# A hybrid decoder layer on eight cores: the input projections rebuilt by column blocks

**Trace summary.** The page is one execution under the profiler, slowest core; times in us unless marked ns, Lnnn a source line. Parts: engine busy times, 40 slices in busy tenths (PEclk is TensorE's granted clock), DMA queues, the critical chain, the costliest instruction groups (busy, mean ns, idle before and its releaser), DMA issues.

```text
span 199.4 us, 1935 instructions; the slowest of 8 cores (192.5 to 199.4 us)
## 1 busy us (share of the span) xinstructions
PE 169.2 (85%) x766; PEld 98.1 (49%) x766; DVE 65.5 (33%) x109; ACT 57.4 (29%) x89; POOL 24.9 (12%) x48
## 2 busy tenths in 40 slices
PE   7589999946499999999999996998998998666451
PEld 7487888411378786766888443332333332112010
DVE  0138742000686699968279213000000000000021
ACT  2249443103534256582962201002002002010010
POOL 1101737950600000000000110000000000000001
PEclk9969999996669999999999999999999999999965
DMA  4999992099996051469999999999999999999801
GB/s 150 232 339 347 343 311 101 10 261 304 309 345 247 0 214 23 187 223 258 316 333 342 332 355 342 350 342 345 347 347 348 343 345 343 353 301 309 267 8 53
DMA packets 8424, 52.97 MB, mean 266 GB/s; under 512 B 1120, under 2 KB 1248, under 8 KB 2528
## 3 DMA queue, kind: packets, MB, share of 16 engines
q1 hardware_dynamic: 7728, 51.51, 78.3%
q0 software_dynamic: 320, 1.05, 1.5%
q10 hardware_dynamic: 368, 0.29, 0.5%
HBM read 52.58 MB, written 0.26 MB: 265 GB/s over the span
## 4 chain that ended last, share of the span: by engine, by line
PE 38%; issue 37%; DMA 9%; DVE 8%; ACT 6%; SPq 0%; POOLq 0%; POOL 0%; DVEq 0%; ACTq 0%
PE ps L352 8%; PE ps L354 8%; PE ps L353 8%; PE ps L367 6%; DMA raw<-w_stream_dram 5%; DMA gain<-norm_g_dram 4%; DVE hidden L873 2%; PE ps L376 2%; ACT w_hi L626 2%; DVE w_lo L801 2%; PE ps L446 2%; PE ps L445 2%; DVE gate_i L872 1%; PE ps L468 1%; PE ps L495 1%
## 5 line engine op out<-in xcount | busy, mean ns | idle before, releaser
L367 PE MATMUL ps<-raw,f 128*64 128x512 f32 x128 | 30.3, 611 | 10.2 <-DMA raw<-w_stream_dram 8.1
L367 PE MATMUL ps<-raw,h_gained 128*64 128x512 f32 x128 | 28.2, 594 | 0.8 <-DVE h_gained L991 0.8
L294 POOL TENSOR_TENSOR rstd<-mean_sq,minus_half 128x1 f32<-128x1 f32 x8 | 6.2, 775 | 139.8 <-DVE mean_sq L998 78.0
L1003 DVE TENSOR_TENSOR y<-ps,h 128x512 f32<-128x512 f32 x1 | 0.7, 693 | 68.6 <-PE ps L367 68.6
L367 PEld LDWEIGHTS ps<-raw,f 128*64 128x64 f32 x128 | 8.4, 136 | 28.9 <-issue 12.5
L352 PE MATMUL ps<-w_hi,u 128*128 128x512 f32 x48 | 20.2, 421 | 0.1
L801 DVE TENSOR_TENSOR w_lo<-raw,w_hi 128x1024 fp32r<-128x1024 f32 (+1 forms) x8 | 14.1, 1775 | 17.5 <-ACT w_hi L626 17.5
L353 PE MATMUL ps<-w_lo,u 128*128 128x512 f32 x48 | 19.0, 396 | 0.0
L354 PE MATMUL ps<-w_hi,u 128*128 128x512 f32 x48 | 19.0, 395 | 0.0
L367 PEld LDWEIGHTS ps<-raw,h_gained 128*64 128x64 f32 x128 | 9.0, 137 | 18.2 <-issue 16.6
L352 PE MATMUL ps<-u,w_hi 128*128 128x512 f32 x32 | 14.2, 443 | 4.5 <-DVE w_lo L801 4.5
(11 more groups left out here) (122 smaller groups left out, 191.7 us busy)
## 6 DMA issues: line engine op xcount, KB each, us to landing
raw<-w_stream_dram SPq DMA_DIRECT2D x46, 1024.0 KB, 18.2
xs<-x_rows_dram SPq DMA_DIRECT2D x4, 512.0 KB, 13.4
gain<-norm_g_dram SPq DMA_DIRECT2D x1, 512.0 KB, 8.2
gate_w<-gate_w_dram POOLq DMA_DIRECT2D x1, 512.0 KB, 6.8
mask<-pad_mask_dram POOLq DMA_DIRECT2D x1, 256.0 KB, 6.4
xo<-x_own_dram SPq DMA_DIRECT2D x1, 256.0 KB, 17.7
final_gain<-final_g_dram SPq DMA_DIRECT2D x2, 128.0 KB, 29.4
bias<-bias_table_dram POOLq DMA_DIRECT2D x1, 192.0 KB, 6.4
```

The costliest lines, as they stand in the source:

```text
L294: pool.tensor_tensor(rstd[0:rows, col:col + 1], mean_sq[0:rows, col:col + 1], minus_half[0:rows, :], ALU.pow)\
L367: ins = pe.matmul(dst[e * OWN:(e + 1) * OWN, :], act, raw[raw_slot(n)][:, cols], start=first, stop=last)
```

**Old kernel.**

| | us |
|---|---|
| median of 3 runs | 203.53 (201.25 to 206.13) |
| the profiled execution | 201.49 |
| its span, slowest core (core 0) | 199.4 |
| spans of the eight cores | 192.5 to 199.4 |
| TensorE busy | 169.2 |
| VectorE, ScalarE, GpSimd busy | 65.5, 57.4, 24.9 |
| bytes moved by DMA | 52.97 MB |

**Task.**

```python
u = rms_norm(h, norm1_g[l])
z = u @ w_in[l]
q, k, v, xl, gl = jnp.split(z, splits, axis=-1)          # 512 columns each
attn = dilated_attention(q, k, v).reshape(B, S, ATTN_WIDTH)   # q and k with partial rope
lru = rg_lru_branch(xl, gl, conv_w[l], conv_b[l], w_rgate[l], b_rgate[l], w_igate[l], b_igate[l], lru_lambda[l])
mixed = jnp.concatenate([rms_norm(attn, attn_out_g[l]), rms_norm(lru, lru_out_g[l])], axis=-1)
h = h + mixed @ w_out[l]
u = rms_norm(h, norm2_g[l])
f = jnp.square(jax.nn.relu(u @ w_mlp_up[l]))
h = h + f @ w_mlp_down[l]
return rms_norm(h, final_g)
```

**Patch.** The reference and the values computed stay the same up to rounding. What is done differently:

- x comes in eight blocks of 128 columns (256 KB each, 2 KB per partition) instead of four row tiles. TensorE turns the raw block, four transposes, as soon as it is there. The gain becomes a value per partition, kept in `params`, applied by ScalarE and VectorE when they split the turned block. The row scale is applied later, on the results: by ScalarE's evacuation for keys, values and own rows; for XL by VectorE with a row vector spread over the partitions by a matmul of ones with four diagonal tiles.
- The order of projections is XL, own panels, K, V. The loop over the 128-row blocks of the weights is outermost: each block (512 columns) is split on its own into a ring of four, and used for all its four channel blocks (XL) or three row tiles (K, V) at once, in as many PSUM banks. XL's blocks are loaded by transfers of 256 KB in turns with x.
- Slots: 20 for raw units, XL, Q, K, V in slots of their own (0 to 9). Output units reuse slots 0 to 3. MLP units go to slots 4, 5, 6, 7, 8, then those in the place of `u` (freed by pairs of V blocks), 9, those in the place of the recurrence's tiles (freed by `y_done`), the ring, and 0 to 3.
- The small tables move from GpSimd's queue to SP's, between the weights.
- Convolution, gates, scores and the rest keep their operations, and are put at other places in the lists. Gates have two pairs of banks, scores four banks. The square roots now come before the exponentials on ScalarE. The sums and the output of the recurrent branch come ahead of the weighted values.
- The filler matmuls are 10, ahead of the first turn.

Of the diff, the new lines of the parts that matter (a line of three dots stands for what is left out, removed lines among it).

Slots and loads:

```diff
+RING = 4
...
 def raw_slot(n):
...
+        return n
     if n < UNIT_MLP:
...
+        return n - UNIT_OUT
     return MLP_SLOTS[(n - UNIT_MLP) % len(MLP_SLOTS)]
...
+            def load_x(kb):
+                sp.dma_start(xs[:, kb, :, :], x_blocks[kb]).then_inc(x_in[kb], 16)
+            def load_block(kb):
+                cols = slice((kb % 4) * COLS, (kb % 4 + 1) * COLS)
+                sp.dma_start(raw[raw_slot(kb // 4)][:, cols], w_stream[kb // 4, :, cols]).then_inc(block_in[kb], 16)
             def load_unit(n):
                 slot, before = raw_slot(n), raw_previous(n)
                 if before in SPLIT_UNITS:
...
+                    sp.wait_ge(lo_done, 4 * (SPLIT_UNITS.index(before) + 1))
                 elif before is not None:
                     wait_used(sp, before)
...
+                elif RAW_COLUMNS <= slot < RAW_LRU:
...
+                    sp.wait_ge(block_used, BLOCK_V + 2 * (slot - RAW_COLUMNS) + 2)
+                elif RAW_LRU <= slot < RAW_RING:
+                    sp.wait_ge(y_done, CB)
...
+                    sp.wait_ge(block_used, BLOCKS)
+                sp.dma_start(raw[slot][:, :], w_stream[n]).then_inc(raw_in[slot], 16)
+            load_x(0)
+            load_block(0)
+            load_x(1)
+            load_block(1)
+            load_x(2)
+            load_x(3)
+            load_block(2)
+            load_x(4)
+            load_x(5)
+            load_block(3)
+            load_x(6)
+            load_x(7)
+            for kb in range(4, KB):
+                load_block(kb)
+            sp.dma_start(mask[:, :], pad_mask).then_inc(mask_in, 16)
+            load_unit(UNIT_QG)
+            sp.dma_start(rope[:, :, :], rope_table).then_inc(rope_in, 16)
+            load_unit(UNIT_QG + 1)
+            sp.dma_start(gate_w[:, :, :, :], gate_w_in).then_inc(gate_w_sem, 16)
+            load_unit(UNIT_QG + 2)
+            load_unit(UNIT_QG + 3)
+            sp.dma_start(bias8[:, :], bias_table).then_inc(bias_in, 16)
+            sp.dma_start(sel, eye_sel[:, P:2 * P]).then_inc(sel_in, 16)
+            for n in range(UNIT_K, UNITS):
+                load_unit(n)
+                if n == UNIT_MLP + 9:
                     sp.wait_ge(scores_done, PAIRS)
```

GpSimd:

```diff
+            pool.wait_ge(sq_done, TILES)
+            then(pool.tensor_scalar(mean_sq[:, 0:TILES], sum_sq[:, 0:TILES], 1.0 / D_MODEL, EPS, ALU.mult, ALU.add))
+            pool.tensor_tensor(rstd[:, 0:TILES], mean_sq[:, 0:TILES], minus_half[:, :], ALU.pow).then_inc(rstd_ready, 1)
+            pool.wait_ge(rstd_ready, 1)
+            pool.wait_ge(eye_in, 16)
+            for t in range(TILES):
+                pool.tensor_scalar(diag[:, t, :], ident, rstd[:, t:t + 1], None, ALU.mult).then_inc(diag_ready, 1)
+            for half in range(2):
+                blocks = slice(4 * half, 4 * half + 4)
+                pool.wait_ge(u_ready, 4 * half + 4)
+                pool.tensor_tensor(u_own[:, blocks, :], u[:, blocks, 0, SEQ - OWN:SEQ].bitcast(f32),
+                                   u[:, blocks, 1, SEQ - OWN:SEQ].bitcast(f32), ALU.add).then_inc(own_ready, 1)
```

TensorE, functions and the start of the order:

```diff
+            def turn(kb):
+                pe.wait_ge(x_in[kb], 16)
+                if kb >= len(TURN_BANKS):
+                    pe.wait_ge(u_ready, kb - len(TURN_BANKS) + 1)
+                for t in range(TILES):
+                    last = pe.transpose(bank(TURN_BANKS[kb % 4])[:, t * P:(t + 1) * P], xs[:, kb, t, :], ident)
+                last.then_inc(x_turned, 1)
+            def lru_input(kb):
+                b = BLOCK_XL + kb
+                pe.wait_ge(lo_done, b + 1)
+                pe.wait_ge(u_ready, kb + 1)
+                for c in range(CB):
+                    ws = slice(c * P, (c + 1) * P)
+                    last = three_passes(bank(c), split(b, 0, ws), split(b, 1, ws), u[:, kb, 0, :], u[:, kb, 1, :],
+                                        kb == 0, kb == KB - 1)
+                    if kb == KB - 1 and c < CB - 1:
+                        last.then_inc(xl_done, 1)
+                last.then_inc(block_used, 1)
+            def spread_rstd():
+                pe.wait_ge(diag_ready, TILES)
+                pe.matmul(bank(RSTD_BANK), ones[:, :], diag[:, :, :].rearrange("p t s -> p (t s)"), start=True, stop=True)\
+                  .then_inc(rstd_spread, 1)
+            def rows_of(kb, first_block, into, done):
+                b = first_block + kb
+                pe.wait_ge(lo_done, b + 1)
+                for kt in range(KEY_TILES):
+                    if kb == 0:
+                        if first_block == BLOCK_K:
+                            pe.wait_ge(rstd_row_ready, 1)
+                        else:
+                            pe.wait_ge(keys_evac, kt + 1)
+                    rows = slice((kt + 1) * P, (kt + 2) * P)
+                    last = three_passes(bank(into[kt]), u[:, kb, 0, rows], u[:, kb, 1, rows], split(b, 0), split(b, 1),
+                                        kb == 0, kb == KB - 1)
+                    if kb == KB - 1 and kt < KEY_TILES - 1:
+                        last.then_inc(done, 1)
+                last.then_inc(block_used, 1)
...
+            keep_warm(3, 10)
...
+            turn(0)
+            turn(1)
+            for kb in range(KB):
+                lru_input(kb)
+                if kb + 2 < KB:
+                    turn(kb + 2)
+                if kb == KB - 2:
+                    spread_rstd()
             own_input()
```

ScalarE, functions and order:

```diff
+            def split_hi(b):
+                if b < BLOCK_K:
+                    act.wait_ge(block_in[b], 16)
+                elif b % 4 == 0:
+                    act.wait_ge(raw_in[raw_slot(block_unit(b))], 16)
+                if b >= RING:
+                    act.wait_ge(block_used, b - RING + 1)
+                cols = slice((b % 4) * COLS, (b % 4 + 1) * COLS)
+                act.activation(w_ring[:, b % RING, 0, :], raw[raw_slot(block_unit(b))][:, cols], ACT.Copy).then_inc(hi_done, 1)
...
+            def u_hi_block(kb):
+                act.wait_ge(x_turned, kb + 1)
+                act.activation(u[:, kb, 0, :], bank(TURN_BANKS[kb % 4]), ACT.Copy, scale=params[:, PAR_N1_G + kb:PAR_N1_G + kb + 1])\
+                   .then_inc(u_hi_done, 1)
...
+            for kb in range(KB):
+                u_hi_block(kb)
+                split_hi(BLOCK_XL + kb)
+                if 3 <= kb < KB - 1:
+                    row_sum(kb - 3)
+            act.wait_ge(rstd_spread, 1)
+            act.activation(rstd_row[:, :], bank(RSTD_BANK), ACT.Copy).then_inc(rstd_row_ready, 1)
+            for kb in range(4):
+                split_hi(BLOCK_K + kb)
+            wait_used(act, UNIT_QG + 3)
+            act.wait_ge(own_rstd_ready, 2)
+            act.activation(own_rows[:, :], bank(OWN_BANK), ACT.Copy, scale=own_rstd[:, :]).then_inc(own_evac, 1)
+            gate_tanh(0)
+            decays(0)
+            split_hi(BLOCK_K + 4)
+            gate_tanh(1)
+            decays(1)
+            act.wait_ge(gl_evac, 1)
+            act.activation(gl_arg[:, :, :], gl_t[:, :, :], ACT.Square).then_inc(gl_squared, 1)
+            split_hi(BLOCK_K + 5)
+            split_hi(BLOCK_K + 6)
+            gate_tanh(2)
+            decays(2)
+            split_hi(BLOCK_K + 7)
+            act.wait_ge(gl_arg_ready, 1)
+            act.activation(gl_arg[:, :, :], gl_arg[:, :, :], ACT.Tanh, scale=(2.0 / np.pi) ** 0.5).then_inc(gl_tanh, 1)
+            split_hi(BLOCK_V)
+            gate_tanh(3)
+            decays(3)
+            split_hi(BLOCK_V + 1)
+            split_hi(BLOCK_V + 2)
+            for kt in range(KEY_TILES):
+                evacuate_keys(kt)
+            split_hi(BLOCK_V + 3)
+            for c in range(CB):
+                root(c)
+            split_hi(BLOCK_V + 4)
+            split_hi(BLOCK_V + 5)
+            split_hi(BLOCK_V + 6)
+            for p in range(PAIRS):
+                exponentials(p)
+                if p == 1:
+                    split_hi(BLOCK_V + 7)
+            evacuate_probs(0)
```

VectorE, functions and the start of the order:

```diff
+            def split_lo(b):
+                cols = slice((b % 4) * COLS, (b % 4 + 1) * COLS)
+                dve.wait_ge(hi_done, b + 1)
+                dve.tensor_tensor(w_ring[:, b % RING, 1, :], raw[raw_slot(block_unit(b))][:, cols], w_ring[:, b % RING, 0, :].bitcast(f32),
+                                  ALU.subtract).then_inc(lo_done, 1)
+            def u_lo_block(kb):
+                dve.wait_ge(u_hi_done, kb + 1)
+                dve.scalar_tensor_tensor(u[:, kb, 1, :], bank(TURN_BANKS[kb % 4]), params[:, PAR_N1_G + kb:PAR_N1_G + kb + 1],
+                                         u[:, kb, 0, :].bitcast(f32), ALU.mult, ALU.subtract).then_inc(u_ready, 1)
+            def evacuate_lru(c):
+                wait_product(dve, BLOCK_XL, xl_done, c, CB)
+                dve.tensor_tensor(conv_in[:, c, CONV_WIDTH - 1:].rearrange("p (h m e) -> p h e m", h=2, e=2),
+                                  bank(c).rearrange("p (h e m) -> p h e m", h=2, e=2),
```

(19 more changed lines are left out.)

537 lines of the change are left out of this document (178 added, 359 removed).

**Estimate beforehand.** Transfers were taken to bound the kernel before by only some 9 us, TensorE's start next. MLP start 111.9, MLP 62.3 and tail 6.5 gave span 180.7, then 182.8, then 184.6 for the median; stated 184, range 177 to 194.

**Effect.** Run time went down by 5.4%.

The changed kernel takes 191.07 us (190.34 to 193.03); the kernel before, run on the same chip beside it, 204.8 (201.25 to 206.13). The ratio of the two is 0.946, with a 95% interval of 0.931 to 0.961. In a few executions of the kernels of this document one half of the chip was disturbed, and they took up to 215 us; medians count them, ratios and intervals leave them out. The profiled execution has a span of 188.4 us on its slowest core (core 1; 183.3 to 188.4 on the eight), where the kernel before has 199.4.

The account below looks back on a forecast made before the run.

Parts of the forecast that it names:

- the laid-out case: Whole kernel: the schedule as planned, giving 184 us, with its own range 179 to 190 and chance 0.61.
- Start: Front: parameter table there at 7.5 us, first product at 9.7 (8.7 to 12), where before it stood at 16.4.
- Recurrence input: First projection on TensorE: 25.9 us of passes, 2.0 for the clock, 0.2 for the softplus series, ending at 37.8.
- Keys and values, the walk of the lists: After own panels: 45.5 us of TensorE work against ScalarE's and VectorE's ordered lists; stalls 1.2 and about 0.3, y_done at 94.5.
- To the MLP: Branch sums, outputs and weighted values after y_done: MLP start at 110.9, or 111.9 with 1 us for a dropped clock.
- Transfers: Weight queue: idle 13 us instead of 26.2, last unit landed near 171.7; landing after 175 would be wrong.
- End by transfers before: End of the kernel before: bound by transfers, by only some 9 us, with TensorE's own start at 121.8 behind it.
- Rival 2: Keys and values: in-order ScalarE and VectorE lists with a ring of four hold TensorE some 8 us; 192, chance 0.15.
- Rival 3: Front: shorter than laid out, 5 us less before the MLP and slots free as much earlier; 179, chance 0.12.
- Rival 1: Front: small transfers serialise at 2.3 us each, last block at 39 instead of 16; 197, chance 0.05.
- Rival 4: Keys and values: gaps between blocks keep TensorE at 1.2 GHz, blocks taking 4.2 us instead of 2.1; 218, chance 0.03.
- rival 5: Weight queue: idle time returns behind other slots, transfers end where they did; about 201, chance 0.04.

Follow-up runs that it names:

- The second edit: Changed kernel, evacuations and first convolution already ahead of K's low halves, with the softplus series moved from the fifth to the second block: 186.29 us, ratio 0.921.
- The first experiment: Changed kernel with VectorE's evacuations of the recurrence products and the first convolution put ahead of the low halves of K: 188.36 us, ratio 0.926.
- lighter last units: Kernel before with the last four MLP units loaded only in their first eighth: 202.25 to 196.92 us, ratio 0.971; the three reorderings likewise: 184.91 to 180.54.
- The hold: The three reorderings plus one more slot and reordered slots, transfers after two blocks of x and two of weights held until parameters landed: 180.88 us, ratio 0.893.
- the three reorderings: Changed kernel with evacuations and first convolution ahead of K's low halves, softplus series at second block, weighted values ahead of recurrent branch sums: 184.91 us, ratio 0.913.

**Why the prediction came out as it did.**

The forecast of a gain and its wide range (177 to 194) held; the figure was 7 us too low, and the laid-out case's own range of 179 to 190 was just missed. Of the 18.7 us that the plan took off, 9.9 were to come from the front and gave 3.15; 8.7 were to come from the MLP and gave 7.7. The profiled span is 188.4 for one laid out at 180.7, so 7.7 us are to be found. By the prediction's own steps:

- *Start.* Parameters at 7.5, first product at 9.7: 7.28 and 9.81 on the slowest core. As predicted there, but not on all cores: 9.24 to 11.96.
- *Recurrence input*, end at 37.8: it ended at 39.1. The term that was mis-sized is the softplus series, entered at 0.2 us. It delayed a low half by 1.5 us, since VectorE spent 4.6 us on it. The second edit confirms it.
- *Own panels*, to 45.0: to 46.2, 7.1 us as laid out, without a wait for weights.
- *Keys and values, the walk of the lists.* This is the step that failed. It let the evacuations and conv(0) lie beside the own panels, with K's low halves ahead of them in the list already done. That needed K's first unit by about 36, as ScalarE is idle from 38.4 in the plan and has then converted four blocks of 0.6 (on core 1 the gates stand 9.4 us behind the start of that conversion, so 36.8 was the latest time without a stall); it was there at 41.05, as the chain shows. Two things make it late, each some 3 us by an estimate from the rows. Only 2.4 MB had come by 13 us (185 GB/s in 0 to 13), where the prediction's 21.0 MB by 64.9 at 340 GB/s (61.8 us, so from 3.1 on) imply 3.4; core 0, with 223 GB/s or 2.9 MB, had the unit 1.5 us earlier. And by 41.05 11.7 MB had come (286 GB/s from the start), where the lists of the queues up to and with this unit hold 10.7: transfers of one queue overlap, and about 1 MB of later ones was already there when it landed. The stall grew from nothing to 4.2 us, and the slow clock behind it made the gates 3.65 us instead of 1.7. The end of the first gates was 54.1 instead of 46.7, 7.4 us late. The first experiment took it away.
- *From there to y_done* 46.2 us, 1.6 fewer than laid out, so y_done is 5.8 us late, at 100.3, where the text had called anything past 98 wrong. The wait before gates(3), 1.2, came as predicted; the hole before the first branch sum is 1.4 instead of 2.4.
- *To the MLP*, 111.9: 118.68. The clock term, taken as 1 us, was 3.3: second output 5.35 instead of 3.65, first eight instructions of the MLP 3.54 instead of 1.94. The prediction asked whether the hole of 2.4 us would drop the clock; both branch sums have a hole (1.40 and 1.18), and on core 1 it fell behind the second. With the weighted values first, both holes and the fall are gone (outputs 3.65 and 3.65 on all eight cores).
- *The MLP*, 62.3 us: 63.3, of which 1.6 are that clock. No wait for weights; allowed were up to 3.
- *Tail*, 6.5: 6.4. The sum of the misses is 5.8 to y_done, 1.0 from there to the MLP, 1.0 in it, less 0.1: 7.7.
- *Transfers*: idle 13 us predicted, 16.1 found, in the stretches named (slots of V, y_done). The last unit landed after 176, predicted 171.7; the text had called anything past 175 wrong. Its own sum, 96.5 and 73.7, gives 170.2, so 1.5 us of the 171.7 have no term. It did not decide, only because TensorE was as late itself. That the two bounds meet within a few us was right: the weighted values moved one, and the other held.
- *End by transfers before*, "by only some 9 us": lighter last units gave 5.3, so it was bound by transfers, by at least that; more than those four units could not show.

Rival 2 had the number (192) and the kind, two in-order lists, but not the mechanism: it blamed a ring of four, and a ring of five changed nothing. That the measured time is near its figure is luck. Rival 3, a shorter front, did not come. Rival 1, small transfers that serialise, needed the last small block at 39; the own panels' weights were there before 39.1. Rival 4 did not come either: from 54.1 to 101 the granted clock was 1.00. Nor did rival 5, as the queue idles 16.1 us and not 26.2. The removed gain broadcast, on which the first hole of the kernel before was blamed, was not worth its wait: taken away alone it leaves 3.0 of the 3.4 us on the slowest core. By the two traces the slots carried the gain: the recurrence weights no longer wait for one, and the stream stays ahead of the MLP. The one slot more shows what a slot can be worth; the new slots alone, in the kernel before, were not tried.

What stays open is why the first microseconds of transfers differ between cores. The hold showed that the large transfers beside the table are a part of it. Whether they are the core's own or those of the others, and whether the rest is the eight cores starting together, was not tried.

**What to carry to other kernels.**

In an engine's in-order list, put work whose input comes from the engines' own chain ahead of conversions that wait for a transfer, however early that transfer is planned: the landing time is the least certain number in the plan. When one bound is lifted, measure how far the next one is, by making the last transfers light for one run; here TensorE and transfers were a few us apart, so that 4.7 us gained at the end of the front gave nothing by themselves. A slot more was worth 3.4 us, about a unit's transfer time of 3.1, where the queue idled for slots.

**What the runs showed of the hardware.**

- The start is not the same on all cores. The 28 KB table of parameters was read at 6.71 to 9.42 us on the eight cores of one execution of the changed kernel, and the first product stood 2.5 us behind it on each, so that they spread over 2.7 us. Between 4 and 8 us the cores with the late table moved 90 to 112 GB/s, the others 222 to 257, with the DMA engines 0.70 and more busy on both.
- A late start can go with an early end: core 0, 1.9 us later than core 1 at its first product, was 3.4 us earlier at y, as it had no long gap with the slow clock behind it.
- The granted clock fell behind a gap, not in it. After the 4.25 us without work it was 0.53 in the next 3.65 us, with TensorE busy throughout; after gaps of 1.40 and 1.18 us around the branch sums it was 0.69 in 113 to 122.
- The same gap did not always have the same effect. The wait of 1.40 us before the first branch sum stands on all eight cores of the changed kernel; the output behind it took 5.30 to 5.35 us on four of them and 3.65 on the other four. Where the gap was gone, in the three reorderings and what was built on them, it took 3.65 on all.
- A transfer of a full queue lands late: 22.4 us behind its issue in the median for a unit of 1 MiB, and when K's first unit landed, about 1 MB of later ones had come too.
